# First expert stage: expert 1 ahead of the context gates and the first key group

### What is the reference?

```python
def first_block(x, ...):
    h = x
    for l in range(DEPTH):
        h = h + hybrid_mixer(rmsnorm(h, norm1_g[l]), ...)
        h = h + hier_moe(rmsnorm(h, norm2_g[l]), ...)     # 32 experts, 2 of them for each token
    return rmsnorm(h, final_norm_g)

def expert_block(args):                                  # inside hier_moe, once for each block of tokens
    toks, e = args
    xb = x[toks]
    hb = jax.nn.silu(xb @ w1[e]) * (xb @ w3[e])          # up products, 1024 -> 512
    return hb @ w2[e]                                    # down products, 512 -> 1024

def token_mixer(h_lat, h_ctx, w_in, b_in, lb, ...):      # second block
    p_ctx = jnp.split(h_ctx @ w_in + b_in, SEG_OFFSETS[:-1], axis=-1)
    ...
    o_ctx, hs_f, hs_b = hgrn_core(p_ctx[0], ...)         # its final states start the latent scans
    r_ctx, ms_f, ms_b = mlstm_core(p_ctx[5], p_ctx[6], p_ctx[7], p_ctx[8], p_ctx[9], ...)
```

### What does the change do?

The context gates, their moves and the first key group leave expert 0 and stand behind expert 1's down products. `STEP`, and the parts of ScalarE and VectorE that belong to the gates and the first group, move one expert later with them. On VectorE the block table, which was made between the slot rows and expert 0's combine weights, is made in expert 4.

```diff
-    STEP = (0, 3, 5, 6, 8, 9, 11, 12, 14, 15, 16, 18, 19, 21, 22, 24, 25, 27)
+    STEP = (1, 3, 5, 6, 8, 9, 11, 12, 14, 15, 16, 18, 19, 21, 22, 24, 25, 27)
...
     def act_early(act, i):
-        if i == 1:
+        if i == 2:
             act.wait_ge(s_az, 1)
...
-        if i == 2:
+        if i == 3:
             act.wait_ge(s_mend, 1)
...
     def dve_step(dve, i):
-        if i == 0:
+        if i == 1:
             dve.wait_ge(s_rows, 2)
...
-        if i == 1:
+        if i == 2:
             dve.wait_ge(s_ln, 1)
...
-                first = known and i == 0
+                first, second = known and i == 0, known and i == 1
...
                 if not first:
                     pe.wait_ge(s_Gw, i + 1)
                     combine()
-                    if x is not None and known:
+                    if x is not None and known and not second:
                         x.pe_main(pe, i)
...
                     mm.then_inc(s_rows, 1)
-                    if x is not None:
-                        x.pe_early(pe, i)
-                        pe.wait_ge(s_rtk, 2)
-                        x.pe_gates(pe)
-                        x.pe_moves(pe)
-                        x.pe_main(pe, i)
+                if x is not None and second:
+                    pe.wait_ge(s_rtk, 2)
+                    x.pe_gates(pe)
+                    x.pe_moves(pe)
+                    x.pe_main(pe, i)
...
-                if mod is None and known and i == 0:
+                second = known and i == 1
+                if x is not None and second:
                     take_y()
                     x.act_gates(act)
                 if x is not None and known:
                     x.act_main(act, i)
-                if mod is None and not (known and i == 0):
+                if mod is None and not second:
                     take_y()
...
-            def rows_and_table():
+            def rows():
...
                 dve.wait_ge(s_rtk, 2)
+
+            def block_table():
                 link(dve.tensor_tensor(cmp[:], ...
...
                 if isinstance(i, int) and i == 0:
-                    rows_and_table()
+                    rows()
...
                     x.dve_step(dve, i)
+                if isinstance(i, int) and i == 4:
+                    block_table()
```

### What does the profiler show before the change?

How to read it: one execution, slowest core, us unless ns; L and a number is a source line. 1 busy time by engine, 2 the same in 40 slices (tenths; PEclk the granted TensorE clock), 3 DMA queues, 4 the chain that set the end, 5 groups by cost and what they waited for, 6 DMA issues and landing times. The chain is left out here.

```text
span 1734.4 us, 28343 instructions
## 1 busy us (share of the span) xinstructions
PE 1421.8 (82%) x12299; PEld 942.9 (54%) x12299; DVE 668.0 (39%) x1804; ACT 229.9 (13%) x466; POOL 63.5 (4%) x90
## 2 busy tenths in 40 slices
PE   7999788899778987679999999998877566666664
PEld 6545456566545654468866855887444333333332
DVE  3523455122224433313856732433264333333223
ACT  2421331110011111022100121222010000000000
POOL 1300100000000000020100100000000000000000
PEclk9999899999889998889999999998979888888888
DMA  9778579999999999864232143232789999999995
GB/s 340 233 283 339 174 277 421 417 419 416 421 410 419 416 416 425 358 219 146 97 110 97 54 164 110 98 130 76 293 332 427 425 427 427 427 427 427 427 427 235
DMA packets 108939, 528.52 MB, mean 305 GB/s; under 512 B 16552, under 2 KB 35184, under 8 KB 84240
## 3 DMA queue, kind: packets, MB, share of 16 engines
q1 hardware_dynamic: 104448, 522.70, 75.1%
q0 software_dynamic: 1936, 3.92, 1.0%
q10 hardware_dynamic: 2432, 0.10, 0.1%
HBM read 525.64 MB, written 1.06 MB: 304 GB/s over the span
## 5 line engine op out<-in xcount | busy, mean ns | idle before, releaser
L1380 PE MATMUL ps<-weight_ring,e_xT 128*32 128x256 f32 x3456 | 256.0, 461 | 173.9 <-DMA weight_ring<-in_w_up_dram 100.5
L1380 PEld LDWEIGHTS ps<-weight_ring,e_xT 128*32 128x32 f32 x3456 | 142.7, 132 | 285.1 <-issue 241.6
L1638 DVE TENSOR_TENSOR e_g<-e_act_g,ps 128x128 f32<-128x128 f32 x64 | 24.9, 389 | 277.1 <-ACT e_act_g L1464 276.0
L1405 PE MATMUL ps<-weight_ring,e_gT 128*32 128x256 f32 x1728 | 105.6, 385 | 5.4 <-DVE e_gT L1642 4.1
L1464 ACT ACTIVATE e_act_g<-ps 128x128 f32<-128x128 f32 x64 | 17.7, 277 | 632.3 <-PE ps L1380 617.6
L1636 DVE TENSOR_TENSOR e_act_g<-e_act_g,ps 128x128 f32<-128x128 f32 x32 | 9.2, 287 | 237.6 <-ACT e_act_g L1464 237.5
L1380 PE MATMUL ps<-e_third,e_xT 128*32 128x256 f32 x640 | 53.2, 505 | 44.4 <-DMA e_third<-in_w_up_dram 44.4
L1405 PEld LDWEIGHTS ps<-weight_ring,e_gT 128*32 128x32 f32 x1728 | 52.0, 110 | 51.3 <-issue 19.0
L990 PE MATMUL ps<-e_nT,e_ctx_w 128*128 128x256 f32 x320 | 73.4, 389 | 6.0 <-DVE e_ctx_gcols L1091 2.6
L1361 PE MATMUL ps<-e_y,e_GwT 32*128 32x256 f32 x1024 | 74.3, 404 | 2.2 <-DVE e_y L1668 1.6
L1353 PE MATMUL ps<-e_n,e_Gt 128*32 128x256 f32 x1056 | 71.9, 389 | 4.2 <-DVE e_y L1668 2.3
(11 more groups left out here) (517 smaller groups left out, 1963.6 us busy)
## 6 DMA issues: line engine op xcount, KB each, us to landing
weight_ring<-in_expert_w_dram SPq DMA_DIRECT2D x96, 2048.0 KB, 20.5
weight_ring<-in_w_in_dram SPq DMA_DIRECT2D x26, 2048.0 KB, 8.7
weight_ring<-in_w_down_dram SPq DMA_DIRECT2D x22, 2048.0 KB, 39.5
weight_ring<-in_w_gate_dram SPq DMA_DIRECT2D x22, 2048.0 KB, 33.5
weight_ring<-in_w_up_dram SPq DMA_DIRECT2D x22, 2048.0 KB, 38.1
weight_ring<-in_w_ada_dram SPq DMA_DIRECT2D x12, 2048.0 KB, 9.2
e_third<-in_w_gate_dram SPq DMA_DIRECT2D x10, 2048.0 KB, 33.4
e_third<-in_w_up_dram SPq DMA_DIRECT2D x10, 2048.0 KB, 38.0
```

Source lines behind the costliest of these rows:

```text
L1380: mm = pe.matmul(ps[32 * j:32 * j + 32, 4, 0:256].rearrange("p (w f) -> p w f", w=2), xT[:, k, :], w13[:, :, k, j * P:(j + 1) * P], start= ...
L1405: mm = pe.matmul(ps[32 * m:32 * m + 32, 5, 0:256], gT[:, j, :], w2[:, j, m * 256:(m + 1) * 256], start=(j == 0), stop=(j == KF - 1))
L1638: dve.tensor_tensor(g[:], spread(act_g[:]), spread(ps[:, 4, P:2 * P]), ALU.mult).then_inc(s_g, 1)
```

### What were the times without the change?

| what | before |
|---|---|
| time, median of 3 runs | 1736.52 us (1734.2 to 1745.67) |
| time of the profiled execution | 1736.1 us |
| its span in the trace | 1734.4 us |
| TensorE busy | 1421.8 us, 82% |
| VectorE / ScalarE busy | 668.0 us, 39% / 229.9 us, 13% |
| DMA | 528.52 MB, mean 305 GB/s |
| mean granted TensorE clock | 0.915 of full speed |

### Did it help?

About level: a run takes 0.3% less time than it did.

| what | before | after |
|---|---|---|
| median of 22 runs each | 1742.49 us (1734.2 to 1747.52) | 1737.32 us (1732.83 to 1740.37) |
| ratio, after to before | | 0.997, interval 0.9958 to 0.9981 |
| time of the profiled execution, its span | 1736.1, 1734.4 us | 1737.64, 1735.9 us |
| TensorE busy | 1421.8 us | 1435.5 us |

The change saves 0.3%, some 5.2 us (3.3 to 7.3 by the interval). The two profiled executions alone would say the opposite, 1.5 us slower: the first trace of the kernel before was a quick one, as the last experiments show.

The account below looks back on a forecast made before the run. The DMA queue at 418 GB/s was taken to bound the first expert stage, so only its idle time counts. Closing 12.8 us less 5.5 us of new holes saves about 7 us: 1729.5 us, range 1723 to 1737.

Parts of the forecast that it names:

- second new hole: Load queue near 280 us: expert 5's w2 waits for expert 3's down products, ending near 281; 1 us lost.
- old hole: Load queue at 84 GB/s from 233 to 249 us, expert 3's weights waiting for expert 1's up products; worth 12.8 us.
- first new hole: Load queue from 249 us: third context group waits for first key group, expert 4's weights for expert 2's up products; 2.5 + 2 us.
- strongest risk: Late gate chain stalls TensorE at expert 3, delaying expert 5's w2: holes of 15 us, 1739 us; no separate chance given.
- off the path: VectorE's block table, moved to expert 4, was claimed not to affect the time; no size given.

Follow-up runs that it names:

- the last experiments: The kernel before and the changed kernel, both run again unchanged for second traces: 1741.02 us (ratio 0.999) and 1735.37 us (ratio 0.9942).

### Why was the prediction right in direction and too high in size?

The forecast was 1729.5 us, 7 us less than before, range 1723 to 1737; measured were 1737.32 us and a saving of 5.2 us. Two steps failed. The starting level was taken 6.0 us too low, which is most of the 7.8 us by which the time was missed; and the second new hole of the queue was put at 1 us and measured 5.0. Two terms are used below. The *stretch* is the time from the issue of expert 2's first load to that of the second mixer's first weights. The *shortfall* is what the queue missed against 418 GB/s in the first 125 us of it.

- **Main cause of the outcome, forecast right.** In the first expert stage the idle time of the weight queue decides, and the change lets expert 3's weights follow expert 2's without a gap. From 233 to 249 us the queue went from 84 to 429 GB/s. Shown by undoing one line: with the third context group's load put back behind expert 2's weights, so that all later loads wait for the key group again, and nothing else changed, the stretch grew from 508.5 to 518.8 us and the kernel took 1746.76 us, 1.0006 of the kernel before where the change has 0.997. Over eight traces the stretch less the shortfall is 498.3 to 499.7 us, whatever the order of the work.
- **The old hole**, forecast 12.8 us from one window; the shortfall over the whole start of the stage was 13.5 us. Near enough.
- **The first new hole** (the queue waits for the first key group, then for expert 2's up products), forecast 4.5 us, measured 4.5 us in the window from 249 to 257 us. The cause is right, the exact agreement is partly luck. Gates and key group were to take 16.1 us from 236.5 us, which ends at 252.6 and not at the 251.5 us that the forecast has; and its second part was put at 2 us, though by its own times it is 1 (the group's load ends at 254, expert 2's up products at 255). In the trace the gates began 1.3 us earlier, at 235.22, and the key group ran longer, 10.02 us for 7.17. Where the key group took 7.17 us, with the second key group moved, this hole was 2.5 us.
- **The second new hole was mis-sized: this step of the mechanism failed.** The forecast was 1 us, from the assumption that expert 3's down products, which release expert 5's w2, would end near 281 us, as the work ahead of them is earlier. It was earlier only as far as expert 3's up products, which ended at 264.9 us for 269.4 before. From there to the start of the down products passed 19.0 us for 13.4, so they ended at 285.8 us, and the hole measured 5.0 us. Of the 5.6 us, TensorE's wait for the row exponentials of the gate chain is 2.67: they used to be ready 9 us early and are now made one expert later, just when they are wanted. The gather and the combine took 1.94 + 1.53 us for 1.07 + 1.15, and the second key group 8.83 us for 7.14, as they fell partly on half the clock. That last difference is no effect of the change: the unchanged kernel's second trace had 8.80 us there and 15.0 us in all, to the changed kernel's 19.0 in both of its traces. With the second key group behind those down products the hole was gone, and the kernel took 1732.26 us, 12 us less than the one before.
- **So the sum** was 12.8 - 4.5 - 1 = 7 us by forecast; by the traces it is 13.5 - 10.2 = 3.3 us, as the stretch says (511.97 - 508.54 = 3.4). The second pair of traces gives 4.2 us. The 22 runs say 5.2, and all three lie inside their interval of 3.3 to 7.3, as do the 7 us of the forecast; so the runs alone do not refute the saving, the hole in the trace does. What the rest is, the traces do not settle.
- **The level was too low.** 7 us were taken from 1736.52 us, a median of three runs, and the range set around that; 22 runs of the same kernel have a median of 1742.49. The range allowed for errors in the saving, not for the spread of the kernel before, 1734 to 1748 us. The trace of before was a quick one too: a second one had a second mixer 3.8 us longer, and one with only the block table moved had a stretch 3.9 us longer.
- **The gate chain as the strongest risk** was rightly named, but not strong enough for a loss: it stalled TensorE by 2.7 us, within a hole of 5.0 us, and the shortfall of 10.2 us in all stayed under the old 13.5.
- **The block table is off the path**, as forecast: moved alone it gave a ratio of 1.0002 (0.9987 to 1.0018).

The rows of TensorE between expert 3's up and down products (the latter start at 282.82 us) in the kernel before:

```profile
264.56 4.89 PE L1380 MATMUL ps<-weight_ring,e_xT 128*32 128x256 f32 x64
269.39 1.05 PE L945 MATMUL ps<-ident,e_ctx_big 4*128 4x4 f32 x8
...
270.95 1.07 PE L1353 MATMUL ps<-e_n,e_Gt 128*32 128x256 f32 x16
271.95 1.15 PE L1361 MATMUL ps<-e_y,e_GwT 32*128 32x256 f32 x16
275.74 7.14 PE L990 MATMUL ps<-e_nT,e_ctx_w 128*128 128x256 f32 x32 [2.64 <-DVE e_ctx_gcols L1091]
```

What ScalarE and VectorE do ahead of the end of that 2.67 us wait (timeline of the changed kernel):

```profile
264.98 0.28 ACT L1463 ACTIVATE e_act_g<-ps 128x128 f32<-128x128 f32 x1 [0.90 <-PE ps L1380]
...
265.28 1.28 ACT L1007 ACT_TABLE_LOAD   x1
...
266.44 0.16 DVE L1082 TENSOR_SCALAR e_ctx_nmend<-e_ctx_mend 4x2 f32<-4x2 f32 x1
...
266.63 0.91 ACT L1007 ACTIVATE e_ctx_big<-e_ctx_big,e_ctx_nmend 4x256 f32<-4x256 f32 x2
```

The Trainium skill (ScalarE: Activation LUTs, "What ACT_TABLE_LOAD costs") gives about 1,283 ns for such a load, and the 1.28 us here agrees. The exponentials wait for two things that end together here: the table load, at 266.56 us, which stands on ScalarE behind the activation of expert 3's up products, and the value `e_ctx_nmend` from VectorE, at 266.60 us. So a shorter table load alone would have gained next to nothing in this trace. But ScalarE's order alone is enough for the wait: with the third group's load put back, VectorE's value was ready at 265.57 us, the table load ran from 273.21 us behind that activation, and TensorE still waited 2.61 us.

### What carries over to other kernels?

Where a stage is bound by one load queue, list for every load what releases it, and follow a moved block of work to each of these releases, not only to the first: here it opened one and delayed two, and a shortfall of 10.2 us stands in the trace where there were 13.5 us before. Closing a hole by moving work behind a release only pays if the next release, on TensorE or through VectorE's order, stays early as well; with the second key group moved behind expert 3's down products too the kernel was 12 us under the one before, with both key groups moved 7 us. For effects under 0.5%, do not set the level by three runs or one trace: compare the stretch that the change touches.

### What did the hardware show that was not expected?

The same products in the same order took different times from one execution to the next, since the lower clock level (granted clock 0.50, that is 1.2 GHz) fell on other work: the key group's 32 products took 7.17, 8.86 and 10.10 us, the gates' 16 took 3.63 or 5.31 us. The waits ahead do not tell the quick draws from the slow ones: TensorE had waited 1.15 us ahead of the key group in all three, and 1.99 us ahead of the gates in both. What does is not shown by these traces. The Trainium skill (TensorE: Matmul & The Clock Gate, "What's actually happening") likewise says that how many products run at the lower clock varies from run to run; these traces agree. In the start of this stage such a draw can go into the time, as loads are released by these products: between two traces with the same order on TensorE the key group differed by 2.9 us and the stretch by 3.9 us, against 3.4 us between the first traces of the two kernels.
